# Waiting for four gathered tiles before the four value products of a half

**Profiler page.** How to read it: one execution, slowest core, us unless ns; L and a number is a source line. 1 busy time by engine, 2 the same in 40 slices (tenths; PEclk the granted TensorE clock), 3 DMA queues, 4 the chain that set the end, 5 groups by cost and what they waited for, 6 DMA issues and landing times. The chain is left out here.

```text
span 1136.2 us, 13459 instructions
## 1 busy us (share of the span) xinstructions
PE 1012.8 (89%) x4687; PEld 536.7 (47%) x4687; DVE 771.9 (68%) x1550; ACT 488.1 (43%) x858; POOL 268.4 (24%) x271
## 2 busy tenths in 40 slices
PE   3998988899999998999999957768898888799997
PEld 3775333434444444444445534445575543544442
DVE  5212577568988998989995559998877673732222
ACT  5212463438787877035546354655553110300000
POOL 0000000000000000005333268866542885000000
PEclk9998999999999998999999956888999999789999
DMA  8202202303131312043011577544349666612210
GB/s 290 79 5 77 84 19 88 148 12 112 38 114 38 114 38 105 1 140 132 21 47 50 133 270 221 172 139 140 114 141 337 218 219 189 208 50 76 75 43 26
DMA packets 67224, 128.46 MB, mean 113 GB/s; under 512 B 10372, under 2 KB 28220, under 8 KB 66644
## 3 DMA queue, kind: packets, MB, share of 16 engines
q1 hardware_dynamic: 55636, 85.31, 22.1%
q0 software_dynamic: 11520, 42.29, 12.2%
HBM read 103.23 MB, written 24.35 MB: 112 GB/s over the span
## 5 line engine op out<-in xcount | busy, mean ns | idle before, releaser
L833 PE MATMUL ps<-WA,hT 128*128 128x512 f32 x448 | 195.0, 597 | 0.3 <-ACTq L1077 0.3
L1345 DVE TENSOR_SCALAR_CACHE_REDUCE R<-scores,bracket 128x512 f16<-128x512 f32 (+4 forms) x160 | 151.9, 1009 | 1.5 <-DVE bracket L1341 0.5
L833 PEld LDWEIGHTS ps<-WA,hT 128*128 128x128 f32 x448 | 85.4, 191 | 107.3 <-issue 107.3
L643 POOL TENSOR_TENSOR WK<-WK,pt 128x512 f16<-128x512 f16 x32 | 48.1, 1517 | 354.9 <-DVE WK L1389 354.9
L1092 ACT ACTIVATE XB<-XB,bracket 32x4100 f16<-32x4100 f32 x32 | 118.7, 3709 | 14.4 <-DVE bracket L1340 14.4
L884 PE MATMUL ps<-hT,WA 128*128 128x512 f32 x256 | 115.1, 605 | 0.0
L884 PEld LDWEIGHTS ps<-hT,WA 128*128 128x128 f32 x256 | 48.4, 194 | 58.8 <-issue 58.6
L1701 POOL DMA_INDIRECT hT<-in_cache_v,row_index x64 | 69.9, 1093 | 25.4 <-issue 15.4
L1701 POOL DMA_INDIRECT hT<-in_cache_k,row_index x64 | 68.3, 1067 | 10.6 <-issue 8.3
L2372 DVE TENSOR_SCALAR rope_sb<-rope_sb 128x1 f32<-128x1 f32 (+2 forms) x11 | 1.7, 153 | 95.5 <-ACT R L2137 94.1
L1765 PE MATMUL ps<-WA 64*128 64x512 f32 (+3 forms) x192 | 50.2, 636 | 17.9 <-DVE nmx L2253 17.2
(11 more groups left out here) (389 smaller groups left out, 1761.2 us busy)
## 6 DMA issues: line engine op xcount, KB each, us to landing
WA<-in_w_in SPq DMA_DIRECT2D x7, 2048.0 KB, 8.3
XB<-in_x_prompt SPq DMA_DIRECT2D x16, 512.0 KB, 7.1
QIT<-out_proj SPq DMA_DIRECT2D x32, 256.0 KB, 3.8
out_proj<-QIT SPq DMA_DIRECT2D x28, 256.0 KB, 2.0
XB<-out_proj SPq DMA_DIRECT2D x6, 1024.0 KB, 9.7
xbc_t<-R SPq DMA_DIRECT2D x8, 528.0 KB, 2.9
out_y_prompt<-R SPq DMA_DIRECT2D x8, 512.0 KB, 2.9
XB<-xbc_t SPq DMA_DIRECT2D x1, 2560.0 KB, 12.2
```

The lines of the kernel that those rows point to most:

```text
L643: nc.gpsimd.tensor_tensor(OBV[par][:, 1, :, :].rearrange("p c (b t) -> p c b t", t=TD), OB[par].rearrange("p c (b t) -> p c b t", t=TD), p ...
L833: ins = pe.matmul(ps[0:m, n % 3, :], hT[:, k, t * P:t * P + m], W[:, buf, k, :], start=(k == 0), stop=(k == KT - 1))
L1345: V.tensor_scalar(junk[:, offs[n]:offs[n] + L], SC[:, offs[n]:offs[n] + L], mid[:, k:k + 1], None, ALU.is_ge, ALU.add, accum_out=cnt[:, k: ...
```

**Old kernel.**

| what | value |
|---|---|
| median of 3 runs | 1134.15 us (1126.1 to 1139.73) |
| profiled execution, its span | 1136.2 us |
| TensorE matmul (PE) busy | 1012.8 us, 89% |
| VectorE (DVE) busy | 771.9 us, 68% |
| ScalarE (ACT) busy | 488.1 us, 43% |
| GpSimd (POOL) busy | 268.4 us, 24% |
| gathers of value tiles | 64, issued 828.1 to 957.7 us |
| records of value products | 128 (two for each product), 874.1 to 961.8 us |

**Task.**

```python
_, sel = lax.top_k(sc, n_top)                      # n_top = 256
phys = page_table[bi, pidx // PAGE_SIZE]
off = pidx % PAGE_SIZE
ksel = jnp.where(in_past, cache_k[layer, phys, off], k_new[bi, nidx].astype(cache_k.dtype))
vsel = jnp.where(in_past, cache_v[layer, phys, off], v_new[bi, nidx].astype(cache_v.dtype))
...
logits = jnp.einsum('bthd,btkhd->bthk', q.astype(jnp.float32), ksel.astype(jnp.float32)) * (HEAD_DIM ** -0.5) + bias
probs = jax.nn.softmax(logits, axis=-1)
return jnp.einsum('bthk,btkhd->bthd', probs, vsel.astype(jnp.float32)).astype(q.dtype)
```

**Patch.** The wait for a tile stood ahead of each product. Now a half first waits for its four tiles and then issues its four products one after the other. Order, operands and the increments of s_G_used stay.

```diff
@@ -1813,8 +1813,10 @@
                     for half in range(2):
                         for j in range(4):
                             n = 2 * NS + 8 * k + 4 * half + j
+                            pe.wait_ge(s_G[n % NG], 16 * (n // NG + 1))
+                        for j in range(4):
+                            n = 2 * NS + 8 * k + 4 * half + j
                             at = 32 * (4 * j + k % 4) + 24 - 8 * (k % 4)
-                            pe.wait_ge(s_G[n % NG], 16 * (n // NG + 1))
                             pe.matmul(ps[32 * j:32 * j + 32, 7, :], strip[half][k // 4][:, at:at + 32], G[n % NG], start=False,
                                       stop=(half == 1 and k % 4 == 3), skip_group_check=True).then_inc(s_G_used, 1)
```

**Estimate beforehand.** The supply of tiles, a GpSimd gather every 1.25 us or a little more, was taken to bound the stretch. Nothing for the products plus 0 to 2 us for later buffer release, on 1134.15, gave 1135 us, range 1127 to 1142.

**Outcome.** Run time went up by 1.3%.

The changed kernel took 1146.29 us in the median (1142.34 to 1153.83) against 1131.47 us of the kernel before, timed beside it: ratio 1.0127, 95% interval 1.0084 to 1.017. It is slower by 14.8 us.

The account below looks back on a forecast made before the run.

Parts of the forecast that it names:

- Four products in a row overlap, and a half ends about 1.1 us after its last landing instead of 1.04: Value products, all tiles landed: four in a row cost about 1.1 us, one coming last about 1.04; effect nothing.
- The ring of eight just fits the later release, 0 to 2 us: GpSimd's gather buffers: later products free them later; fits barely, costing 0 to 2 us over the few supply-bound halves.
- The sum behind the step: A half's first tile: 3.75 us issues, 0.95 + 3.7 last landing, 1.1 products; 9.5 us against 10 us.
- The clock stays at 1.00: TensorE in the value products: granted clock, 1.00 through this stretch, was given no cost in the sum.
- The way it could fail: TensorE waits in single gaps of some 4 us, clock falls earlier, about 1149 us; slower by over 1% 0.11.
- The tail from 962 us on is unchanged: Everything after the value products, from 962 us on: the change alters nothing there.

**Why the prediction was wrong.**

Forecast was 1135 us, between 1127 and 1142, with 0.83 for no difference over 1%. Measured were 1146.29 us against 1131.47 us (ratio 1.0127, 1.0084 to 1.017), and 1143.66 us against 1134.65 us (ratio 1.0075, 1.0043 to 1.0107) in a second timing. Both medians lie above the range. The excess is 1.27% in the first and 0.75% in the second, which by itself would be within 1%.

**The main cause.** The kernel is slower because TensorE's clock falls to its lower level, 1.2 instead of 2.4 GHz, in the stretch of the value products. There TensorE follows, in many halves, a supply of tiles that come every 1.25 us or more. Before the change it did a product of about 1.04 us for each and stood still for 0.2 to 1.8 us between two; the granted clock was 1.00. With the change it stands still for 6.55, 5.26, 4.62, 5.00 and 3.17 us ahead of five of the sixteen halves, and the granted clock over the stretch is 0.78, which comes to (1 - 0.78) / 0.5 = 44% of its time at 1.2 GHz, an estimate that takes every moment to be at one of the two levels. The work behind the gaps then takes longer: four products 1.94 instead of 1.06 us, one chunk's work of the scan 8.9 instead of 6.9 us, and the last piece of it, which is shorter, 7.98 instead of 4.14 us. The stretch grows from 88.21 to 100.28 us. What shows that the clock is the cause: with useless products, each of a tile's 512 columns with zero weights, put behind the wait for each of the first three tiles of a half and everything else of the change kept, the granted clock was 1.00, the stretch 88.87 us and the ratio to the kernel before 1.0007 (0.9974 to 1.0039). With the same products cut to 64 columns the granted clock was 0.79, the stretch 100.63 us and the ratio 1.0104 (1.0051 to 1.0157).

The Trainium skill names this pattern in "TensorE: Matmul & The Clock Gate", section "HAM oscillation — how this bites in real kernels": bursts of matmuls parted by long waits for a DMA start again and again at the throttled clock. This case's trace agrees: 6.55 us of waiting, then four products in 1.94 us instead of 1.06.

Point by point:

- *Four products in a row overlap, and a half ends about 1.1 us after its last landing instead of 1.04.* Held at full clock: four products take 1.06 us behind a short wait in the changed kernel, and 1.07 us with the waits filled. It failed where the clock had fallen: 1.94 us. So the sum "1.1 against 1.04, nothing" was only good for a clock that the change itself took away.
- *The ring of eight just fits the later release, 0 to 2 us.* Held as far as the timing resolves it. With the kernel before issuing each product as its tile lands but releasing a half's four buffers together, the kernel took 1132.94 us, ratio 1.0002 (0.9973 to 1.0031), and the stretch 87.35 us. In the changed kernel GpSimd does wait for releases, 22.3 us in all ahead of its value gathers. Of this, 6.5 us come ahead of the first gather of the stretch, so 15.8 us inside it, against 2.0 us before (8.8 - 6.8). This is the slow clock coming back through the ring: with the waits filled and the release again behind the fourth tile, it was 3.7 us (11.4 - 7.7). A late group of products delays the gathers of the next, which makes the next gap. The sum behind the step (9.5 us needed against 10 us until GpSimd comes round) counts the 0.95 us of the last issue twice: the last gather starts at 957.70 and its product at 961.36, so 3.7 us already runs from the start of the issue, and the sum is about 8.5 us for a tile that lands that fast.
- *The clock stays at 1.00.* This is the step that failed. The way it could fail was stated, with the right mechanism (one long gap for several short ones, then chunk work at 1.2 GHz) and a price of some 14 us, 1149 us in all; anything slower by over 1% was given a chance of 0.11, and the step was left out of the sum. That 1149 us came near the 1146.29 us measured is in part luck. The price was 7 us more of chunk work in each of two groups; the profile shows 2.0 us more in each of two chunks, 3.8 us more in the last piece of the scan, and 0.87 us more in each of six halves, some 13 us in all, of the same size as the 12.1 us by which the stretch grew. The rows to weigh it were there: behind the stretch, in the kernel before, TensorE waits twice for VectorE,

```profile
970.73 1.91 PE L1965 MATMUL ps<-QIT 32*32 32x64 f32 x16 [4.94 <-DVE WK L2366]
...
985.91 10.50 PE L1977 MATMUL ps<-WK,KIT 32*128 32x128 f32 x48 [2.68 <-DVE hT L2416]
```

and the granted clock was 0.83 from 970.70 to 985.90 (0.50 in its first 2.3 us, 1.00 again from 976 us on) and 0.51 from 985.90 to 1000.00. The gaps that the change would make lie between these two, 2.68 and 4.94 us, by the prediction's own arithmetic: three more issues of 1.25 us, 3.75 us, until the fourth tile. The gap was also sized too short, 4 us where the longest was 6.55: ahead of that half one gather follows the next after up to 1.69 us, and the last product could start only 5.2 us after the start of the last issue, where the prediction counted 4.65.
- *The tail from 962 us on is unchanged.* Held within 1 us: 173.9 us before, 174.9 us after.

What stays open is why the two timings of the changed kernel differ (14.8 and 9.0 us). The profiles give 12.1 and 9.2 us for the stretch, with a granted clock of 0.78 and 0.81: the two whole chunks behind long gaps took 8.9 and 8.9 us in the first and 7.5 and 7.8 us in the second, where the clock came back sooner. No run was made on what decides how soon. How long a gap may be is open too: the clock also fell behind 2.28 us of waiting in the second profile of the changed kernel (940.84), while the work behind 2.06 us of waiting in the first (925.64) ran at 1.00.

**What to carry to other kernels.**

An engine that follows a supply and is not the bottleneck may still need its small work spread out: here TensorE kept its clock when it worked on each tile as it landed, and when it waited for four it paid in what stood behind the wait, the scan's work too. Before gathering waits into one, compare the new gap with the gaps behind which the kernel's granted clock already falls, the short ones too. If a batch is needed, filling the wait with throwaway products is a way out that cost nothing measurable here with products of 512 columns; with products of 64 columns it gained nothing.

**What the runs showed of the hardware that was not expected.**

- Pieces of work in a gap didn't save the clock by being there. In the second group, products of 0.33 to 0.42 us with 0.60 to 2.33 us between them were followed by four products in 1.94 us, and the granted clock over the stretch was 0.79; with products of some 1.07 us at the same places it was 1.00.
- Being busy doesn't by itself bring the clock back as fast everywhere. In the changed kernel the last piece of the scan (944.78 to 952.76) ran at a granted clock of 0.50 to its end, with TensorE busy all of the 7.98 us, while a whole chunk behind the gap of 6.55 us was back at 1.00 for its last 4.0 us (892.13 to 896.17).
- Work added to a stretch can make it shorter. PE's busy time in the stretch was 69.56 us in the changed kernel and 83.41 us with the added products, and the stretch was 11.4 us shorter with them (100.28 against 88.87 us).
- One start at the low clock cost nothing that can be measured: in the run that only held the buffers, the first eight products took 3.64 us instead of 1.92 at a granted clock of 0.50, the clock was back within the chunk's work behind them, and the stretch was 87.35 us all the same. The wait ahead of it was only 1.96 us (865.55).
- Four products on separate strips of 32 columns cost little more than one: 1.06 us for four, 1.04 us for one that stands alone. The Trainium skill has such packing in "TensorE: Matmul & The Clock Gate", section "Part 3: Packing small matmuls — row/col tiling", with 2.38 times for three column tiles of 512 columns. This trace shows more for its float32 products: 4 * 1.04 / 1.06 = 3.9 times for four, against products that each stand alone.
